# MLP up product of the sample rows: weights stationary and samples moving, hi and lo parts added by VectorE

### What is the reference?

```python
D_MODEL, D_FF = 1024, 4096
# hp: 1024 prompt rows, hs: 64 sample rows, both through finish_layer
f = jnp.square(jax.nn.relu(rms_norm(h, g_pre_mlp) @ w_mlp_up)) @ w_mlp_down
return h + rms_norm(f, g_post_mlp)
```

### What was edited?

The weights' high and low parts become the stationary operands and the samples move. For each of the two tiles and each of the 8 blocks of 128 input features there are two matmuls: the high weights with both parts of the samples (128 columns), and the low weights with the samples' high part (64 columns). The result has features on partitions, with the product of the samples' high part in columns 0 to 63 of each tile and that of the low part in columns 64 to 127. The second product is gone; VectorE adds the two halves and takes relu and square in one further instruction, in place of two on ScalarE.

```diff
             def sample_copy(w):
                 act.wait_ge(up_s, w + 1)
+                if w:
+                    act.wait_ge(fs_f, 2 * w - 1)
                 act.activation(scp[:, :, :], ps[:, 4, 0:2 * P].rearrange("p (a n) -> p a n", a=2), ACT.Copy).then_inc(s_cp, 1)

             def hidden_sample(w):
-                act.wait_ge(up_f, w + 1)
-                if w:
-                    act.wait_ge(fs_l, w)
-                x = ps[:, 5, 0:2 * SROWS].rearrange("p (a n) -> p a n", a=2)
-                act.activation(fsf[:, :, :], x, ACT.Relu).then_inc(fs_f, 1)
-                act.wait_ge(fs_f, 2 * w + 1)
-                act.activation(fsf[:, :, :], fsf[:, :, :], ACT.Square).then_inc(fs_f, 1)
                 act.wait_ge(fs_f, 2 * w + 2)
                 act.activation(fs[:, :, w, 0, :], fsf[:, :, :], ACT.Copy).then_inc(fs_h, 1)
...
+            def hidden_sample_sum(w):
+                dve.wait_ge(s_cp, w + 1)
+                dve.tensor_tensor(fsf[:, :, :], scp[:, :, 0:SROWS], scp[:, :, SROWS:], ALU.add).then_inc(fs_f, 1)
+                dve.wait_ge(fs_f, 2 * w + 1)
+                dve.scalar_tensor_tensor(out=fsf[:, :, :], in0=fsf[:, :, :], scalar=0.0, in1=fsf[:, :, :], op0=ALU.max, op1=ALU.mult)\
+                    .then_inc(fs_f, 1)
...
                 dve.tensor_tensor(c11, ps[:, 1, :], c11, ALU.add).then_inc(c_add, 1)
                 if w + 1 < N_PAIR:
                     up_low(w + 1, 0)
+                hidden_sample_sum(w)
...
             def up_sample(w):
                 if w:
                     pe.wait_ge(s_cp, w)
-                both = up_tile(w)
-                out = ps[:, 4, 0:2 * P].rearrange("p (a n) -> p a n", a=2)
-                for k in range(KD):
-                    for part in range(2):
-                        mm = pe.matmul(out, xs[:, k, :, :].rearrange("p a n -> p (a n)"), both[:, :, part, k * P:(k + 1) * P],
-                                       start=k == 0 and part == 0, stop=k == KD - 1 and part == 1)
+                for t in range(2):
+                    high, low = up_operand(w, t, 0), up_operand(w, t, 1)
+                    for k in range(KD):
+                        c = slice(k * P, (k + 1) * P)
+                        pe.matmul(ps[:, 4, t * P:(t + 1) * P], high[:, c], xs[:, k, :, :].rearrange("p a n -> p (a n)"),
+                                  start=k == 0, stop=False, skip_group_check=True)
+                        mm = pe.matmul(ps[:, 4, t * P:t * P + SROWS], low[:, c], xs[:, k, 0, :],
+                                       start=False, stop=k == KD - 1, skip_group_check=True)
                 mm.then_inc(up_s, 1)
-
-            def up_fold(w):
-                pe.wait_ge(s_cp, w + 1)
-                if w:
-                    pe.wait_ge(fs_f, 2 * w - 1)
-                for t in range(2):
-                    mm = pe.matmul(ps[:, 5, t * SROWS:(t + 1) * SROWS], scp[:, 1 - t, :], fold[:, :].bitcast(f32), start=True, stop=True)
-                mm.then_inc(up_f, 1)
```

More of the change, by code:

```diff
@@ L300, in build @@
         folds = sem("fold_set")
-        up_c, up_s, up_f, up_m = (sem("up_" + n) for n in ("plain", "sample", "sample_folded", "product"))
+        up_c, up_s, up_m = (sem("up_" + n) for n in ("plain", "sample", "product"))
         c_cp, s_cp, c_add, c_relu, f_r = (sem(n) for n in ("part_copied", "sample_copied", "part_added", "hidden_relu", "hidden_ready"))
@@ L1534, in _ @@
             sum_low(S1, 1)
+            hidden_sample_sum(0)
             up_low(2, 0)
@@ L1543, in _ @@
                 .then_inc(s_lo_r, 1)
+            hidden_sample_sum(1)
             up_sums_last(2)
@@ L2097, in up_pair @@
                 product(0, sum_of(S2), columns(tw, 1, 0), False)
-                up_fold(w)
                 if q == 0:
@@ L2129, in _ @@
             plain_up(1, 0, 0, 1)
-            up_fold(0)
             plain_up(1, 1, 1, 1)
@@ L2133, in _ @@
             plain_up(1, 2, 0, 0)
-            up_fold(1)
             plain_up(1, 3, 1, 0)
@@ L2146, in down_tile_free @@
                 elif p == 1:
-                    if j == 0:
-                        pe.wait_ge(fs_f, 2 * N_PAIR)
                     if j == 1:
```

### What did one profiled run look like?

How to read it: one execution, slowest core, us unless ns; L and a number is a source line. 1 busy time by engine, 2 the same in 40 slices (tenths; PEclk the granted TensorE clock), 3 DMA queues, 4 the chain that set the end, 5 groups by cost and what they waited for, 6 DMA issues and landing times.

```text
span 1286.8 us, 17190 instructions
## 1 busy us (share of the span) xinstructions
PE 1271.6 (99%) x6843; PEld 1116.1 (87%) x6843; DVE 731.0 (57%) x1238; ACT 506.6 (39%) x950; POOL 102.8 (8%) x148
## 2 busy tenths in 40 slices
PE   8999999999999999999999999999999999999997
PEld 7999989999999998888888888888888888888885
DVE  6488842222222225646976565666553466886976
ACT  7355634111111133534543333333334334344653
POOL 4002672000000000100000000000000000000110
PEclk9999999999999999999999999999999999999999
DMA  9211011111111116422142424242477732244552
GB/s 277 88 34 34 18 34 39 42 42 49 50 33 50 50 33 199 145 91 74 58 180 105 166 104 166 104 167 102 171 269 254 252 107 82 82 117 150 163 176 107
DMA packets 42096, 143.50 MB, mean 112 GB/s; under 512 B 5250, under 2 KB 5330, under 8 KB 39946
## 3 DMA queue, kind: packets, MB, share of 16 engines
q1 hardware_dynamic: 37632, 127.48, 29.3%
q0 software_dynamic: 4240, 14.66, 3.8%
q10 hardware_dynamic: 146, 0.27, 0.1%
HBM read 103.74 MB, written 39.75 MB: 112 GB/s over the span
## 4 chain that ended last, share of the span: by engine, by line
PE 93%; DVE 3%; ACT 2%; issue 1%; DMA 0%; DVEq 0%; ACTq 0%
PE ps L1707 11%; PE ps L1708 11%; PE ps L1709 11%; PE ps L2188 8%; PE ps L2187 8%; PE ps L2189 8%; PE ps L2062 7%; PE ps L2064 7%; PE ps L2063 7%; PE ps L1957 7%; PE ps L2044 2%; PE ps L1728 2%; PE ps L2196 1%; PE ps L2195 1%; DVE pr L1267 1%
## 5 line engine op out<-in xcount | busy, mean ns | idle before, releaser
L1707 PE MATMUL ps<-xn,wr 128*128 128x384 f32 (+2 forms) x624 | 209.2, 335 | 0.0
L1708 PE MATMUL ps<-xn,wr 128*128 128x384 f32 (+2 forms) x624 | 206.8, 331 | 0.0
L1709 PE MATMUL ps<-xn,wr 128*128 128x384 f32 (+2 forms) x624 | 206.6, 331 | 0.0
L2188 PE MATMUL ps<-op 128*128 128x512 f32 x448 | 175.8, 393 | 0.0
L2187 PE MATMUL ps<-op 128*128 128x512 f32 x448 | 175.3, 391 | 0.0
L2189 PE MATMUL ps<-op 128*128 128x512 f32 x448 | 175.2, 391 | 0.0
L1556 DVE TENSOR_TENSOR op<-opf,op 128x512 fp32r<-128x512 f32 x112 | 81.0, 724 | 103.6 <-ACT op L1047 103.5
L1040 ACT ACTIVATE op<-opf 128x512 fp32r<-128x512 f32 x112 | 70.7, 631 | 166.4 <-DMA opf<-hidden_operands 166.4
L1145 DVE TENSOR_TENSOR wr<-raw,wr 128x1024 fp32r<-128x1024 f32 x36 | 44.5, 1235 | 139.4 <-ACT wr L710 139.4
L1707 PEld LDWEIGHTS ps<-xn,wr 128*128 128x128 f32 x624 | 117.9, 189 | 1.8
L1708 PEld LDWEIGHTS ps<-xn,wr 128*128 128x128 f32 x624 | 118.0, 189 | 1.3
(11 more groups left out here) (341 smaller groups left out, 2508.8 us busy)
## 6 DMA issues: line engine op xcount, KB each, us to landing
raw<-in_weights SPq DMA_DIRECT2D x74, 512.0 KB, 3.7
hidden_operands<-fo SPq DMA_DIRECT2D x16, 1792.0 KB, 5.9
opf<-hidden_operands SPq DMA_DIRECT2D x112, 256.0 KB, 2.7
wb<-in_weights SPq DMA_DIRECT2D x32, 512.0 KB, 4.7
xrow<-in_x_prompt SPq DMA_DIRECT2D x8, 512.0 KB, 8.3
xr<-in_x_prompt POOLq DMA_DIRECT2D x8, 512.0 KB, 5.8
residual_rows<-h POOLq DMA_DIRECT2D x8, 512.0 KB, 3.0
hb<-residual_rows SPq DMA_DIRECT2D x8, 512.0 KB, 3.7
```

The source lines that it names most:

```text
L1707: pe.matmul(out, wh, rh, start=(i == 0), stop=False)
L1708: pe.matmul(out, wh, rl, start=False, stop=False)
L1709: mm = pe.matmul(out, wl, rh, start=False, stop=(i == last))
L2188: pe.matmul(out, x[:, 0, rows_], x[:, 3, :], start=False, stop=False)
```

### What were the times without the change?

| | |
|---|---|
| time, median of 3 runs | 1290.06 us (1289.16 to 1290.25) |
| profiled execution: time, span | 1288.5 us, 1286.8 us |
| PE busy | 1271.6 us (99%), 6843 instructions |
| PEld (weight loads) busy | 1116.1 us (87%), 6843 instructions |
| DVE busy | 731.0 us (57%) |
| ACT busy | 506.6 us (39%) |
| granted TensorE clock | 0.997 |
| chain that ended last | PE 93%, DVE 3%, ACT 2% |

### What happened to the run time?

Run time went up by 1.7%.

The changed kernel takes 1311.49 us (median of 4 runs, 1309.55 to 1314.01), the kernel before 1289.61 us in the same session: slower by 1.7% (ratio 1.0174, 95% interval 1.0161 to 1.0187).

The account below looks back on a forecast made before the run. TensorE was taken to bound the stage: 3.6 us added a pair against 2.36 us removed (1.91 product, 0.45 fold), net 1.2 us, 16 x 1.2 = 20 us over the kernel, giving 1309 us, range 1295 to 1314 us.

Parts of the forecast that it names:

- What bounds the stage: Stage from 643 to 925 us: TensorE busy 281.69 of 282.00 us, so only the change's time on TensorE counts.
- The floor of 0.11 us: New sample product: each load with its short matmul takes at least 0.11 us, 32 x 0.112 = 3.6 us a pair.
- The main rival: New sample product: matmuls take about 0.06 us each, 1.9 us a pair, kernel ends at 1283 us; chance of faster 0.10.
- The case between: New sample product: only the 64-column matmuls fall below the floor, about 1297 us; no chance of its own given.
- The fold's term: Second product after the old sample product: its four records cost TensorE 0.45 us a pair, removed by the change.
- halve twice over: New sample product: claimed that columns streamed halve twice over while instructions double, to 32 matmuls a pair.

### Why was the prediction right?

**The main cause.** The new sample product loads a 128x128 stationary tile 32 times for each of the 16 feature pairs, where the old one did 16 times, and each load with its short matmul costs TensorE 0.11 us. In the trace after, the product takes 3.58 us a pair; before, the product and the fold took 1.91 + 0.45 = 2.36 us. 16 x 1.22 us = 19.5 us, on an engine that stood still for 0.3 us in 282 before and not at all after. In the trace after, the records of the loads start 0.11 us apart through the whole product. With only 64 columns loaded in half of the loads, and as many instructions and moved columns as in the changed kernel, it took 1294.2 us instead of 1311.49, and a pair of matmuls 0.17 us instead of 0.22: it is the load that sets the time.

**What bounds the stage: right.** The prediction said that TensorE alone counts, as it was busy 281.69 of the 282.00 us from 643 to 925 us. After the change it is busy 282.00 of 282.00. The two VectorE operations per pair that the change adds take 0.58 us (about 0.6 was estimated) and hold TensorE up nowhere in that stretch.

**The floor of 0.11 us: right.** It was read from attention score products of 128 columns and from the records of the second product (the fold) of 64 columns, and taken as the price of any load with a short matmul. The score products run in pairs side by side, each on half of the array, so that the 0.11 us there is the step on either half; that the new matmuls, which fill the array, would pay the same was assumed, and it held. The product took 3.58 us a pair where 3.6 were summed. The main rival was that the new matmuls stream at a column a cycle, 0.06 us each, and the kernel ends at 1283 us. It fell: with 128 columns in place of 64 in half of the matmuls the kernel took 1309.14 us and the step was still 0.11 us. Its sum had also given the 64-column matmuls the 0.06 us of 128 columns; at half of that its own rule leads to an estimated 1275 us, further still from the measured time. The case between, 64-column matmuls alone below the floor (1297 us), fell with it.

**The fold's term: right, a little small.** The prediction gave it 0.45 us a pair, 7.2 us in all. In the kernel before with the fold alone left out, the sample products start 20.98 us apart instead of 21.47: 0.49 us a pair, 7.9 us in all. The time fell by 5.8 us, with an interval from about 3 to 8 us, as a wait for VectorE grew from 0.3 to 1.3 us.

**What the sum did not hold: the clock.** 1309 us were predicted. Two runs at a mean granted clock of 0.996 took 1309.55 and 1309.75 us; two at 0.993 and 0.992 took 1313.23 and 1314.01, and the median, 1311.49 us, lies between. In the profiled run the clock fell to 1.2 GHz for about 3.4 us right after three of the sample products and cost 1.6 us each time. The prediction counted with the one clock level of the trace before, where the stage shows none of this. The difference is 2 us of 22.

**What was luck: the last microsecond.** 1309 us against 1309.55 and 1309.75 us is closer than the terms were. By the starts of the sample products (21.47 us apart before, 22.64 after, where the clock stayed) the change costs 1.17 us a pair and 18.7 us in all, not 19.5. The 1.3 us that are missing to the 20 us of these two runs lie, as far as the traces tell, outside the sample products, where the profiled runs of these kernels differ by as much: from the last sample product to the end they took 361.5 to 363.4 us.

**Columns are the wrong measure here.** The prediction said that the streamed columns "halve twice over"; that is so only of a single matmul, which goes from 256 to 128 or 64. In all they fell from 16 x 256 = 4096 to 16 x 192 = 3072 a pair, by a quarter, and the fold went too; by columns the change would have gained. By loads it doubles the product's work. The forecast went by loads, so this slip cost it nothing.

### What carries over to other kernels?

Cost a small matmul by the larger of its two sides: in these traces a 128-column stationary fp32r tile took 0.11 us to load, as long as about 256 moving columns take to stream (0.119 us). With few rows, here 64, it was better by some 20 us to hold the rows still and move the weights past them, 256 columns a load, even with a second product to turn the result, than to hold each weight tile still for 64 or 128 moving columns. The price could be read beforehand from short matmuls that the kernel already had, by the step between starts and not by the records' durations.

### What had not been expected

The clock fell to half right after some products made of short matmuls, though PE's records show no gap: three times for about 3.4 us in the profiled run after, not at all in that stage before. The three are not scattered: they follow every fourth sample product, 92.2 us apart. With the same matmuls in another order, the two tiles in turn, the falls came again, three of them 92.3 us apart (that run's mean clock was 0.992). With 128 moving columns in all 32 matmuls the stage kept a clock of 1.00, and four runs had a mean of 0.996 to 0.997; with half of the weight columns in the low loads the stage kept 1.00 too. Why the clock falls after every fourth of these products, and in two of the four forms alone, stays open.

The steps of unequal short matmuls mislead. In the trace after, a 128-column matmul seems to take 0.145 us and a 64-column one 0.08; with equal columns both took 0.11, and the records of the weight loads start 0.11 us apart either way. Only the sum over the pair is a price.
